# Two-layer hybrid encoder on eight cores: biases from scaled identities, tiles and residual loaded during the attention, norm weights applied while rounding

## The diff under test

Three parts, all for the odd layer.

Staging slots 2 to 5 move onto the memory `x_ring`, and h1 onto `s5_rows`; both were freed with the even layer's state arrays and are now held for the whole program. In the attention stage SP, after eo2, waits for the scores of the edges (`e_scored`) and then sends eo3, eo4, the residual and eo5, eo6, eo7 and ok, each tile with its usual wait for the slot.

The biases are made from `dist` (rounded, once as it is and once times the root of 2, with a rest for the latter only) as the moving operand, and eight identities scaled by 2^-1 to 2^-8 as the stationary one. ACT makes these eight behind the root of the mean square. DVE's four bias groups and the rounded identity go.

x1 is no longer written: ACT rounds h1 with the norm weights as its scale, and DVE's x1 lo is (h1 x weight) - x1 hi in one operation.

```diff
+        add_stage(m, m.xring, NSTAGE[1] - NSTAGE[0])
+        m.h1 = m.rows[:, 0:8 * NQ].rearrange("p (k n) -> p k n", k=8)
...
             send_tiles(m, sp_, NT0 + NREADY)
+            sp_.wait_ge(e_scored, 1)
+            send_tiles(m, sp_, NT0 + NREADY + 2)
+            sp_.dma_start(m.h1, a["x_query"]).then_inc(m.x_loaded, 16)
+            send_tiles(m, sp_, NT0 + NREADY + NSTAGE[1])
...
-            sp.dma_start(h1, a["x_query"]).then_inc(x_loaded, 16)
             send_tiles(m, sp, NT)
...
-                pe.wait_ge(bias_split, n + 1)
+                if n == 0:
+                    pe.wait_ge(slopes_ready, NH1 // 2)
+                    pe.wait_ge(dist_split, 1)
...
-                    for part in (bias_hi, bias_lo):
-                        nc.tensor.matmul(sc[n % 2][:, BANK * b:BANK * b + 2 * NKEY], ident,
-                                         part[:, h0 + 2 * b:h0 + 2 * b + 2, :].rearrange("p h n -> p (h n)"),
-                                         start=part is bias_hi, stop=part is bias_lo)
+                    slope = slopes[:, h0 // 2 + b, :]
+                    o = BANK * b
+                    nc.tensor.matmul(sc[n % 2][:, o:o + 2 * NKEY], slope, dist_hi, start=True, stop=True, skip_group_check=True)
+                    nc.tensor.matmul(sc[n % 2][:, o:o + NKEY], slope, dist_lo, start=False, stop=True, skip_group_check=True)
...
-                act.wait_ge(x1_scaled, t + 1)
-                act.activation(x1hi[:, t, :], x1[:, t, :], ACT.Copy).then_inc(x1_hi_done, 1)
+                act.activation(x1hi[:, t, :], h1[:, t, :], ACT.Identity, scale=m.p["od"][:, t:t + 1]).then_inc(x1_hi_done, 1)
...
             act.activation(rs1, acc[:, 0:NQ], ACT.Sqrt, scale=-1.0 / D, bias=m.eps).then_inc(rs_done, 1)
+            for e in range(NH1 // 2):
+                act.activation(slopes[:, e, :], m.ident, ACT.Copy, scale=2.0 ** -(e + 1)).then_inc(slopes_ready, 1)
             pair_round(act, "oq", 2)
...
-            dve.tensor_copy(ident, m.ident)
+            root2 = 2.0 ** 0.5
+            dve.tensor_copy(dist_hi[:, NKEY:2 * NKEY], dist)
+            dve.tensor_scalar(dist_hi[:, 0:NKEY], dist, root2, None, ALU.mult).then_inc(dist_rounded, 1)
+            dve.wait_ge(dist_rounded, 1)
+            dve.scalar_tensor_tensor(dist_lo, dist, root2, dist_hi[:, 0:NKEY].bitcast(F32), ALU.mult,
+                                     ALU.subtract).then_inc(dist_split, 1)
...
-                    dve.tensor_tensor(x1lo[:, k, :], x1[:, k, :], x1hi[:, k, :].bitcast(F32),
-                                      ALU.subtract).then_inc(x1_lo_done["dve"], 1)
+                dve.scalar_tensor_tensor(x1lo[:, k, :], h1[:, k, :], m.p["od"][:, k:k + 1], x1hi[:, k, :].bitcast(F32),
+                                         ALU.mult, ALU.subtract).then_inc(x1_lo_done["dve"], 1)
...
-            bias(0)
...
-                ring.wait_emptied(dve, n)
-                dve.tensor_scalar(x1[:, t, :], h1[:, t, :], m.p["od"][:, t:t + 1], None, ALU.mult).then_inc(x1_scaled, 1)
...
-                if t == 1:
-                    bias(1)
             x1_rest(7)
             rest_to(TILE["oq3"])
-            bias(2)
...
             rest_to(TILE["og5"])
-            bias(3)
```

More of the change, by code:

```diff
@@ L159, in close, with add_stage, add_split @@
         self.ctx.close()
-def add_slots(m, area, name, nstage, nsplit):
-    stage = area.take(f"w_raw_{name}", nstage * KD * P).rearrange("p (s k n) -> p s k n", s=nstage, k=KD)
+def add_stage(m, raw, nstage):
+    stage = raw[:, 0:nstage * KD * P].rearrange("p (s k n) -> p s k n", s=nstage, k=KD)
+    m.stage += [stage[:, s] for s in range(nstage)]
+def add_split(m, area, name, nsplit):
     hi, lo = (area.take(f"w_{x}_{name}", nsplit * KD * P, F32R).rearrange("p (s k n) -> p s k n", s=nsplit, k=KD)
               for x in ("hi", "lo"))
-    m.stage += [stage[:, s] for s in range(nstage)]
     m.split += [(hi[:, s], lo[:, s]) for s in range(nsplit)]
@@ L278, in kernel_program @@
         m.w_lo = {e: sem(f"w_lo_{e}") for e in ("dve", "pool")}
-        m.whi3, m.wlo3 = add_slots(m, always, "a", NSTAGE[0], NSPLIT[0])
+        add_stage(m, always.take("w_raw", NSTAGE[0] * KD * P), NSTAGE[0])
+        m.whi3, m.wlo3 = add_split(m, always, "a", NSPLIT[0])
         m.w_loaded = [sem("w_loaded") for _ in range(NSTAGE[1])]
         assign_slots(m)
+        m.rows = always.take("s5_rows", 2 * TC * NCH)
+        m.xring = always.take("x_ring", 3 * KD * PIECE)
+        add_stage(m, m.xring, NSTAGE[1] - NSTAGE[0])
+        m.h1 = m.rows[:, 0:8 * NQ].rearrange("p (k n) -> p k n", k=8)
+        m.x_loaded = sem("x_query_loaded")
         states = Area(nc)
-        m.rows = states.take("s5_rows", 2 * TC * NCH)
         m.ca = states.take("ca", 2 * G2 * (TC + 1) * GC)
-        m.xring = states.take("x_ring", 3 * KD * PIECE)
         m.uq = states.take("u_query", G * NYC).rearrange("p (g c) -> p g c", g=G)
@@ L1512, in odd_stage @@
                      for i in range(2)] for j in range(2))
-    h1, x1 = cols("h1", 8, NQ), cols("x1", 8, NQ)
+    h1 = m.h1
     rs1 = area.take("root_h1", NQ)
@@ L1524, in odd_stage @@
     m1hi, m1lo = (cols(x, 8, OWN, F32R) for x in ("mix1_hi", "mix1_lo"))
-    bias_hi, bias_lo = (cols(x, NH1, NKEY, F32R) for x in ("bias_hi", "bias_lo"))
-    ident = area.take("ident_r", P, F32R)
+    dist_hi, dist_lo = area.take("dist_hi", 2 * NKEY, F32R), area.take("dist_lo", NKEY, F32R)
+    slopes = cols("slope_identities", NH1 // 2, P, F32R)
     dist = area.take("dist", NKEY)
@@ L1578, in odd_stage @@
     NT = len(TILES)
-    x_loaded, mix_hi_done, x1_scaled, x1_hi_done, sq_done, ms_done, rs_done, rs_moved, rs_inv = (m.sem(x) for x in (
-        "x_loaded", "mix_hi_done", "x1_scaled", "x1_hi_done", "sq_done", "ms_done", "rs_done", "rs_moved", "rs_inv"))
+    mix_hi_done, x1_hi_done, sq_done, ms_done, rs_done, rs_moved, rs_inv = (m.sem(x) for x in (
+        "mix_hi_done", "x1_hi_done", "sq_done", "ms_done", "rs_done", "rs_moved", "rs_inv"))
     mix_lo_done = {e: m.sem(f"mix_lo_{e}") for e in ("dve", "pool")}
@@ L1967, in _ @@
             c.link(dve.memset(dist[HD:P, 0:HD], -MASK))
[L1968 to L1994 removed]
+            root2 = 2.0 ** 0.5
[4 more added lines that the diff above has]
+                                     ALU.subtract).then_inc(dist_split, 1)
+            rest_to(TILE["eo3"])
+            def x1_rest(k):
+                dve.wait_ge(x1_hi_done, k + 1)
+                dve.scalar_tensor_tensor(x1lo[:, k, :], h1[:, k, :], m.p["od"][:, k:k + 1], x1hi[:, k, :].bitcast(F32),
+                                         ALU.mult, ALU.subtract).then_inc(x1_lo_done["dve"], 1)
+            dve.wait_ge(m.x_loaded, 16)
             for t in range(8):
```

20 lines of the change are left out of this document (3 added, 17 removed).

## The computation

```python
h = h + _even_layer(h, ...)          # ends in  concat(y_sb, y_ssm) @ w_out
# odd layer
z = _rmsnorm(h, norm_g) @ w_in       # q 16 heads, k and v 2 heads, gate
s_band = q @ k * scale - slopes[h] * dist        # slopes[h] = 2 ** (-(h + 1) / 2)
p = softmax over (s_meta, s_band) with a sink per head
out = h + (p @ v * silu(gate)) @ w_out
```

## Where the time went without the edit

| | |
|---|---|
| median of three runs | 486.49 us (484.63 to 486.62) |
| profiled execution | 488.13 us, span 486.4 us |
| spans of the cores | 477.3 to 486.4 us |
| busy, core 7 | PE 83%, DVE 70%, ACT 43%, POOL 14% |
| attention stage, core 7 | 288 to 363.9 us |
| odd stage, core 7 | 363.9 to 486.4 us |

### Its profile

The page is one execution under the profiler, slowest core; times in us unless marked ns, Lnnn a source line. Parts: engine busy times, 40 slices in busy tenths (PEclk is TensorE's granted clock), DMA queues, the critical chain, the costliest instruction groups (busy, mean ns, idle before and its releaser), DMA issues. The chain is left out here.

```text
span 486.4 us, 7627 instructions; the slowest of 8 cores (477.3 to 486.4 us)
## 1 busy us (share of the span) xinstructions
PE 405.7 (83%) x3003; PEld 367.7 (76%) x3003; DVE 341.9 (70%) x697; ACT 209.9 (43%) x378; POOL 68.3 (14%) x73
## 2 busy tenths in 40 slices
PE   0898792876979998799699878999988779899777
PEld 0898792776979998799699645566777679889467
DVE  7764778895059999555556744799935998976790
ACT  5743401325640300444432414777533456647720
POOL 1000003300220030137532110111000220000000
PEclk9999897759889999799889997899998778888868
DMA  7984258833036020013200004010008555942021
GB/s 210 327 299 140 88 177 103 199 102 122 1 37 116 35 86 1 1 44 88 88 1 0 1 26 148 0 46 1 2 1 249 211 173 174 291 142 87 1 86 44
DMA packets 16852, 48.06 MB, mean 99 GB/s; under 512 B 5504, under 2 KB 6016, under 8 KB 16672
## 3 DMA queue, kind: packets, MB, share of 16 engines
q1 hardware_dynamic: 15472, 43.24, 28.6%
q0 software_dynamic: 768, 2.16, 3.4%
q10 hardware_dynamic: 576, 2.16, 1.3%
HBM read 43.69 MB, written 2.69 MB: 95 GB/s over the span
## 5 line engine op out<-in xcount | busy, mean ns | idle before, releaser
L230 PE MATMUL wide<-x_hi,w_hi_a 128*128 128x352 f32 (+1 forms) x224 | 75.3, 336 | 30.4 <-DVE w_lo_a L216 30.4
L230 PE MATMUL wide<-x_lo,w_hi_a 128*128 128x352 f32 (+1 forms) x224 | 74.4, 332 | 0.0
L230 PE MATMUL wide<-x_hi,w_lo_a 128*128 128x352 f32 (+1 forms) x224 | 74.1, 331 | 0.0
L230 PEld LDWEIGHTS wide<-x_hi,w_hi_a 128*128 128x128 f32 x224 | 47.7, 213 | 31.3 <-DVE w_lo_a L216 17.8
L1139 DVE RECIPROCAL squares<-squares 128x352 f32<-128x352 f32 (+1 forms) x16 | 34.0, 2127 | 29.6 <-ACT squares L1027 29.6
L209 ACT ACTIVATE w_hi_a<-w_raw_a 128x1024 fp32r<-128x1024 f32 x32 | 33.2, 1048 | 42.1 <-DMA w_raw_a<-w_even 18.6
L230 PEld LDWEIGHTS wide<-x_hi,w_lo_a 128*128 128x128 f32 x224 | 47.8, 214 | 0.0
L230 PEld LDWEIGHTS wide<-x_lo,w_hi_a 128*128 128x128 f32 x224 | 47.8, 213 | 0.0
L216 POOL TENSOR_TENSOR w_lo_a<-w_raw_a,w_hi_a 128x1024 fp32r<-128x1024 f32 x13 | 31.2, 2409 | 70.5 <-ACT w_hi_a L209 70.5
L952 PE MATMUL wide<-w_hi_a,x_hi 128*128 128x256 f32 (+1 forms) x104 | 31.2, 300 | 7.7 <-DVE k_or_s L1035 4.6
L216 DVE TENSOR_TENSOR w_lo_a<-w_raw_a,w_hi_a 128x1024 fp32r<-128x1024 f32 x19 | 23.6, 1243 | 13.9 <-ACT w_hi_a L209 13.8
(11 more groups left out here) (366 smaller groups left out, 1097.8 us busy)
## 6 DMA issues: line engine op xcount, KB each, us to landing
w_raw_a<-w_even SPq DMA_DIRECT2D x24, 512.0 KB, 4.4
w_raw_b<-w_odd SPq DMA_DIRECT2D x12, 512.0 KB, 4.9
ca<-x_rows SPq DMA_DIRECT2D x8, 512.0 KB, 10.4
w_raw_a<-w_odd SPq DMA_DIRECT2D x6, 512.0 KB, 4.9
w_raw_b<-wo_odd SPq DMA_DIRECT2D x5, 512.0 KB, 4.0
x_ring<-x_cols SPq DMA_DIRECT2D x3, 704.0 KB, 9.5
k_or_s<-x_cols SPq DMA_DIRECT2D x3, 704.0 KB, 12.8
w_raw_a<-wo_even SPq DMA_DIRECT2D x4, 512.0 KB, 8.7
```

The costliest lines, as they stand in the source:

```text
L230: ins = nc.tensor.matmul(out, w[:, k], x[:, k, cols], start=(k == 0 and n == 0), stop=(k == KD - 1 and n == 2))
```

## Expected

Core 7, ending last, was taken as bound by a load wait, then DVE's loop, with PE the bound in the scores. 10.8 us up to the scores plus 0.86 there, 11.7 off 486.5, gave 474.8; range 471 to 479.

## Timing with the edit

The edit saved 2.4% of the run time.

The changed kernel takes 473.63 us (median of 4 runs, 472.29 to 475.77), the kernel before 485.62 beside it (4 runs, 484.63 to 486.62). The ratio is 0.9759, interval 0.9724 to 0.9794: 12.0 us less, where 11.7 were forecast. The profiled execution took 475.77 us. Some executions of every kernel here are slower, with a lower granted clock on the cores of a die; the ratios leave these out, and where that moves a median by more than 0.2 us the median leaves them out as well.

A forecast was written before the change was run, and what follows sets the result against it.

The forecast's parts named there:

- Loads and start of the stage: Start of the odd stage on core 7: early tiles land in time, first residual add 6.35 us earlier.
- The loop of eight: Loop over eight output tiles: DVE's turn falls from 2.91 to 2.56 us, with weight lo staying at 1.58.
- PE's pace: PE in the loop of eight tiles: 2.79 us per tile, key product starting at 386.95, not 397.64.
- ACT behind it: ACT after the loop: eight identities take 2.0 us, 0.55 hidden by the second key product; squares start 10.8 us earlier.
- The chain to 426.02 moves by 10.8: From ACT's squares to the last q rows at 426.02: the chain stays as it is and moves by 10.8 us.
- Scores: Bias matmuls of the scores on PE: two per group shrink to 208 columns, saving 0.86 us over four groups.
- The clock rivals: Clock of cores in the odd stage: core 5 slows, 476.9 us, chance 0.15; or core 7 falls less, 470.5, chance 0.1.
- The first, core 5 brought down to core 7's pace: Odd stage: denser matmuls slow core 5 to core 7's pace, so it ends 2.06 us behind; 476.9 us, chance 0.15.
- The second, core 7 falls less: Odd stage: core 7's clock falls less, gaining up to 4.3 us more; 470.5 us, chance 0.1.
- New stall: Before the scores: late oq5, slower identities or PE's low level replace the removed stall; 478.2 to 479.8 us, chance 0.12.
- Slower: Attention: early loads disturb it, up to 13 us of traffic, 487.8 us at a full standstill; chance 0.03.

The follow-up runs named there:

- root first: Changed kernel with identities made ahead of the loop and other slots for oq4 and oq5, so ACT rounds them around the squares: 474.76 us, ratio 0.9742.
- the added wait: Kernel with x1 written again, plus one wait: POOL's add of squares also waits for x1 hi; 476.89 us, ratio 0.9802.

## Afterwards

### Why the prediction was right, and where it was not

The direction, the overall mechanism and the total held (474.8 forecast, 473.6 measured); several of its steps did not. Step by step, on core 7:

- *Loads and start of the stage.* Right. First residual add 6.58 us earlier relative to the stage's start, 6.35 forecast. No tile was waited for.
- *The loop of eight.* This step failed in one term. I took weight lo at 1.58 with POOL's adds beside it and got a DVE turn of 2.56; it is 1.22, since POOL's add now starts second. DVE's own turn is 2.26 (2.41 less the 0.15 of waiting; with the loads late, where DVE starts behind PE and doesn't wait, it is 2.17), and PE sets the pace. Had the lo part stayed long, three of the experiments say what that costs: 2.6 us with x1 written (476.89 against 479.5), 2.9 us from one extra operation to two (475.44 to 478.31, with 0.18 us a turn of it being the operation itself), 2.5 us on the kernel before, by its ratio. The first two compare runs of different series; by the ratios they are 2.2 and 2.4. The Trainium skill ("SBUF — State Buffer", under "Who interferes with whom") says that a VectorE instruction with two inputs in SBUF contends with a GpSimd instruction that reads SBUF, that the shared ports are an exclusive lock, and that the order of issue decides who blocks. The traces agree: 1.22 and 1.48 in one order, 1.66 and 0.65 in the other. I had both numbers of DVE's part in the earlier trace rows, and did not ask for POOL's start beside them.
- *PE's pace.* Also off, and both ways. I used 2.79 us a tile, from the earlier trace rows at a granted clock of 0.81. In the loop it is 2.41, at 1.00. But the first tile runs at the low level (1.2 GHz) behind 2.03 us of idle time, in PE's timeline of the changed kernel:

```profile
368.28 0.68 PE L1692 MATMUL wide<-split_mix,w_hi_a 128*128 128x416 f32 x1 [2.03 <-DVE split_mix L1959]
...
371.18 0.59 PE L1692 MATMUL wide<-split_mix,w_hi_a 128*128 128x416 f32 x1
...
371.74 0.59 PE L1692 MATMUL wide<-split_mix,w_hi_a 128*128 128x416 f32 x1
```

  0.56 us a k step instead of 0.30: over the first tile 2.1 us. In the kernel before, the first tile on core 7 ran with k steps of 0.30 us behind the same 2.03 us. What it costs the head is read across the cores: core 5, whose first tiles ran at 1.00 behind the same idle time, has 29.94 us, four cores, which fell within the first tile, 31.5, and cores 1, 2 and 7, with the longest low stretch, 32.4. With the identities out of the way the groups are 29.15, 30.7 and 31.6 us. The key product started 10.2 us earlier in the stage, 10.7 forecast.
- *ACT behind it.* The identities took 1.70 us, 0.8 of it open (2.0 and 1.5 forecast), and the two key products 6.2 us, 6.65 forecast. Together the head lost 11.47 us, 10.8 forecast. The edit that takes their open part away gives about that much back.
- *The chain to 426.02 moves by 10.8.* It did not move whole: the middle is 1.1 us longer on core 7 and 0.9 on average. PE's wait for the q rows ends 18.3 us behind the squares in both kernels (2.67 us long, before 2.16). Behind the wait the matmuls of 256 columns take 0.21 to 0.22 us from start to start, against the 0.12 of the key product:

```profile
417.75 0.84 PE L1716 MATMUL wide<-ident,rows 128*128 128x128 f32 x4 [2.67 <-DVE rows L2028]
418.60 0.41 PE L1666 MATMUL bank<-w_lo_b,split_x 128*128 128x256 f32 x1
418.82 0.63 PE L1666 MATMUL bank<-w_hi_b,split_x 128*128 128x256 f32 x2
```

  That is the low level again, and where it falls decides the middle. In all 14 profiles a core whose low stretch begins 17.7 to 19.9 us behind the squares has a middle of 22.9 us or more (23.2 as a rule). A core without one, or with one at 6 to 7 us, has 21.5 to 22.1 (21.65 as a rule): PE comes to the q rows early there and waits for them anyway (2.05 us on core 0 with the bias groups). With this change all eight cores have the late stretch; with the bias groups put back all eight have the early one. Core 0 of either kernel, a stretch in the columns of the earlier trace rows: the changed kernel (squares at 395.48) from 415 on, then the one with the bias groups (squares at 395.05) from 402 on. In the other's stretch each was granted 1.00:

```profile
415.00:418.00 3.00, 3.00 (x16) 3.00 (x16) 2.52 (x3) 0.00 (x0) 0.00 (x0) 0.51 0.48 149
```

```profile
402.00:405.00 3.00, 3.00 (x17) 3.00 (x16) 2.48 (x7) 1.88 (x4) 0.00 (x0) 0.51 0.98 325
```

  Why the stretch comes early with the one and late with the other, no run shows.
- *Scores.* 0.4 us by the kernel with the bias groups, 0.86 forecast: the durations were those of a lower clock. At 0.19 and 0.10 us the eight shorter matmuls should still give 0.7; where the rest goes is not shown.

That the total came out closer than its steps is luck. The mean over the cores is 11.0 us less in the odd stage; the six cores that kept their clock in the tail before gained 9.9. Core 7 lost 15.45 there (11.47 - 1.10 + 5.08), of which the tail's 5.08 is nearly all clock: from 420 to 450 it is granted 0.96 now and was granted 0.81 before, in the row of the same stretch of core 7 of the kernel before,

```profile
420.00:450.00 30.00, 27.84 (x168) 25.39 (x168) 22.51 (x48) 19.09 (x47) 0.00 (x0) 0.81 0.45 141
```

and the six cores with no such loss had tails of 51.3 to 51.8 already. Against it stand the 2.95 us by which it came into the stage later: 488.13 - 15.45 + 2.95 = 475.6, against the 475.77 of the profiled execution.

*The clock rivals.* The first, core 5 brought down to core 7's pace, did not happen in this execution: every core was granted 1.00 from 380 to 390, with PE busy for 9.8 us of the 10 or more, and from 420 to 440 all but core 7. Core 5 of the changed kernel from 380 to 390, the same columns:

```profile
380.00:390.00 10.00, 9.86 (x72) 9.57 (x71) 8.54 (x17) 6.21 (x12) 5.29 (x5) 1.00 0.70 213
```

The Trainium skill ("TensorE: Matmul & The Clock Gate", under "Seeing it yourself") has a die held at 13/16 once three of its cores run dense matmuls; these rows do not agree. Other executions do in part: with one operation more in the turn, and with root first, all eight cores were granted 0.81 to 0.82 from 380 to 390, and those of die 0 were back at 1.00 by 396, with PE still busy. Core 0 of the kernel with one operation more:

```profile
380.00:390.00 10.00, 10.00 (x65) 9.77 (x65) 8.42 (x17) 5.79 (x11) 4.21 (x4) 0.81 0.57 194
```

So the first rival's condition does occur; these kernels took 475.44 and 474.76 us. The second, core 7 falls less, came true in its tail, as above: 486.49 - 15.45 would be 471.0 but for the later start. *New stall:* no; ACT waited for no tile before the scores, and the landed tiles were early. *Slower:* no; the attention took as long as before, to 0.1 us.

**Do the parts add up?** Not to be told from the medians. Undone one at a time from 473.6: loads 4.9, bias groups 2.1, x1 5.9, 12.9 in all against 12.0. But by the ratios to the kernel before beside each (0.9823, 0.9772 and 0.9848 against 0.9759) they are 3.1, 0.6 and 4.3, 8.0 in all. By the mean odd stage they are 1.1, 0.6 and 3.6, 5.3 of 11.0, where 1.2 of the 11.0 is the tail of cores 6 and 7. So in the traces the parts together bring more than the sum of what each costs when undone. The early loads show it: 4.45 us of head on the kernel before, 1.8 in the changed one. The x1 part is for the most part the order of DVE and POOL: the added wait takes the odd stage from 109.82 to 106.47 us, against 106.19 for the changed kernel, and the turn from 2.91 to 2.47, against 2.41. What is left for DVE's shorter work is 0.06 us a turn, since PE is the bound there; by the medians it is 0.9 or 3.3 us, by which of the two series of the changed kernel is taken.

### What to carry to other kernels

When an edit shortens or lengthens work on DVE by some tenths, look up which POOL instructions run beside its long two-input operations and which of each pair starts first; adding a wait to the one that has time is worth trying (one line, 0.5% on the kernel before). Once a load wait and a DVE bound are gone, ask what PE does in the gap ahead of its next stretch: on seven of the eight cores a wait of 2 us was followed by some 3 to 5 us at half speed, and the heads of these cores are 1.6 to 2.5 us longer. And compare traces core by core at the same granted clock: a low stretch that falls behind the last wait instead of ahead of it made 1.5 us here, as much as an edit. With all cores loading at once, what a late load costs must be read core by core (heads of 31.75 to 36.34 us here), not from the mean.

### What was not expected of the hardware

A start 0.06 us ahead was enough to hold the shared access for DVE (1.22 and 1.66), one 0.08 us behind enough to lose it (1.66 and 0.65); the loser's instruction is stretched, the winner's is not. With the loads late again, the first two tiles landed for core 7 some 8 and 12 us after their issue from 367.04 on (rounds of eo3 and eo4 begin at 374.95 and 379.12), where the twelve loads of the earlier trace rows had a median of 4.9 us. The granted clock behind the same 2.03 us of idle PE stayed 1.00 on core 5 of the changed kernel and was at the low level for a time on the others.
